# Recurrence of a hybrid trunk on Trainium2: an empty step between scores and transposes in the common order of four chains

## The chip, the cores and the metric

One Trainium2 chip, one core of it. The metric is the device time of one execution of the whole program in microseconds (us), lower is better.

## The reference, cut to what matters

Two layers (DEPTH = 2) over 128 context tokens and 512 latent tokens, width 1024. Each layer runs a normalisation with modulation, three parallel head groups (2-D neighbourhood attention, a bidirectional RWKV-7 recurrence, windowed attention), an output projection, and an expert-choice feed-forward with 16 experts. The change touches only the order in which the recurrence is run:

```python
def rwkv_step(s, inp):
    decay, kk, kka, k, v, r = inp
    sa = jnp.einsum('dbhvk,dbhk->dbhv', s, -kk)
    s = s * decay[..., None, :] + sa[..., None] * kka[..., None, :] + v[..., None] * k[..., None, :]
    return s, jnp.einsum('dbhvk,dbhk->dbhv', s, r)
...
    s_fin, o = lax.scan(rwkv_step, s0.astype(F32), xs)     # 2 directions, 4 heads, 64x64 state each
    y = jnp.transpose(o[:, 0] + o[::-1, 1], (1, 0, 2, 3))
```

## The kernel before, in words

All tokens (640) are handled as NT = 5 tiles of 128. The kernel does not scan token by token: within a tile it builds the scores of keys, queries and removal vectors against each other, inverts a triangular 64x64 block system by LEVELS = 5 doubling levels, and then carries the state over to the next tile.

The recurrence is split into four chains. Chain c = 2b + p is direction b (unit b, forward or backward) and head pair p; chains 0 and 1 share the unit 0, chains 2 and 3 the unit 1. One tile of one chain is a list of 18 steps, `RW_STEPS` (L309):

- S, the scores (TensorE, L856), whose results VectorE multiplies by masks into SBUF (L1357, L1358, L1360; the semaphore value is called "masked");
- T, transposes of keys and values (TensorE L866, copied out by ScalarE L618). They go into the same two PSUM banks as the scores, and so wait for "masked". GpSimd's three mask products (L471, L474, L477) wait for it too, and belong to T;
- F, the first block factor (L874, ScalarE L622);
- Y and Z for each of the five levels: Y (L886) is copied by ScalarE (L625) and used by Z (L896), which VectorE adds (L1367); the next Y waits for that add. GpSimd (L480) prepares a masked operand for the next Y;
- W, U, V, R: right-hand sides and solutions (L903 and L906, L917, L925), each copied by ScalarE (L629, L633). With R come two pieces of work for another purpose, the modulation of a later stage: a transpose (L840) and a product with a weight piece that was streamed in (L832), with a ScalarE copy (L601). Only tiles 0 to 3 have these (16 pieces a layer);
- O, output and new state (L932 to L940), with VectorE's L1374 to L1378, and L1322, which scales the state for the next tile. The next S of the same chain waits for the new state.

Once per tile and unit VectorE computes the decays for the next tile in three pieces: "sums" (L1336 to L1338), "products" (L1341 to L1343) and "factors" (L1346 to L1349). Between sums and factors ScalarE takes the exponentials (L610, L611, L614). `RW_AHEAD` attaches these to steps of the unit's second chain: sums behind Y of level 0, products behind Z of level 0, factors behind Y of level 1.

`RW_ORDER` (L312 to L319) is the common order. It runs in rounds t; in round t chain c does its step t - `RW_START[c]`, chains in the order 0, 1, 2, 3, and after the last step of a tile goes to the first of the next. TensorE, VectorE, ScalarE and GpSimd each walk through this same list (L843, L1325, L604, L462), each issuing what it has for a step and passing over steps for which it has nothing. Every engine keeps to that order, so that an instruction that waits holds up everything behind it on its engine. In what follows S0 is the step S of chain 0, Z2_3 the step Z of level 2 of chain 3, and so on. With offsets 0, 4, 9, 13 and 18 steps, these rounds of a tile (counted from a round in which chain 0 begins a tile) matter below:

```
round  0: S0, U1, Y3_2, Y1_3 + factors of unit 1     round  8: Z2_0, Z0_1 + products of unit 0, O2, W3
round  1: T0, V1, Z3_2, Z1_3                         round  9: Y3_0, Y1_1 + factors of unit 0, S2, U3
round  7: Y2_0, Y0_1 + sums of unit 0, R2, Z4_3      round 10: Z3_0, Z1_1, T2, V3
round 16: R0, Z4_1, Y2_2, Y0_3 + sums of unit 1      round 17: O0, W1, Z2_2, Z0_3 + products of unit 1
```

Of the kernel before, what the change touches and what calls it, by code (L numbers as in the profile page):

```python
# [115 lines left out]
LEVELS = 5  # L116
# [42 lines left out]
def program(nc, io):  # L159
    with ExitStack() as ctx:  # L160
# [145 lines left out]

        RW_STEPS = ["S", "T", "F"] + [x for i in range(LEVELS) for x in (("Y", i), ("Z", i))] + ["W", "U", "V", "R", "O"]  # L309
        RW_AHEAD = {("Y", 0): "sums", ("Z", 0): "products", ("Y", 1): "factors"}  # L310
        RW_START = (0, 4, 9, 13)
        RW_ORDER = [(b, 0, 0, step) for b in range(2) for step in RW_AHEAD.values()]  # L312
        for t in range(NT * len(RW_STEPS) + RW_START[-1]):
            for c in range(4):
                n, k = divmod(t - RW_START[c], len(RW_STEPS))
                if 0 <= n < NT:
                    RW_ORDER.append((c // 2, c % 2, n, RW_STEPS[k]))
                    if RW_STEPS[k] in RW_AHEAD and c % 2 and n + 1 < NT:
                        RW_ORDER.append((c // 2, 0, n + 1, RW_AHEAD[RW_STEPS[k]]))  # L319

# [1350 lines left out]
```

How the kernel before makes its waits and increments, by code:

```python
        @block.sync  # L356
        def _(sp):
            for dst, src in ((cst[:, :], io["cst"]), (xT[:, :, :], io["xT"]), (condT[:, :, :], io["cond"])):
                sp.dma_start(dst, src).then_inc(sem["boot"], 16)
            for l in range(LAYERS):
                for g in range(4):
                    sp.wait_ge(sem[f"used{g}"], l * INCS[f"used{g}"] + 1)
                sp.dma_start(par[:, :], io["par"][l]).then_inc(sem["par_in"], 16)
                for i in range(ADA_FIRST):
# [3 lines left out]
                def piece(name, i):  # L369
                    nonlocal n
                    late = min(max(n - STREAM + 1 - RW_PIECES, 0), ADA_LATE)
                    if 0 < late and n - STREAM - RW_PIECES < ADA_LATE:
                        sp.wait_ge(sem["rw_mod"], l * INCS["rw_mod"] + 4 * late)
                    elif n >= STREAM:
                        sp.wait_ge(sem["stream_used"], l * INCS["stream_used"] + n - STREAM + 1 - late)
                    sp.dma_start(stream[:, n % STREAM, :, :], io[name][l, i]).then_inc(sem[f"stream{n % STREAM}"], 16)
                    n += 1
                for i in range(RW_PIECES):
                    if i == STREAM:
                        sp.wait_ge(sem["h_part"], l * INCS["h_part"] + KD)
                        sp.dma_start(state[:, 0:3:2, :, :], io["state"][l]).then_inc(sem["state_in"], 16)
                    piece("w_in", W_IN_PIECES - RW_PIECES + i)
                for i in range(STREAM):
```

## Time and profile before

| | us |
|---|---|
| time, median of 3 runs (lowest, highest) | 3027.39 (3014.69, 3042.88) |
| the profiled execution, its own time | 3012.86 |
| its span in the profile | 3010.8 |
| TensorE busy in the span | 2759.3 (92%) |
| VectorE, ScalarE, GpSimd busy | 811.6, 642.5, 287.3 |
| mean granted TensorE clock | 0.92 of full speed |

The profile comes from one execution. The recurrence runs from about 153 to 403 us in the first layer and from about 1641 to 1892 in the second; the rest is projections, attention and experts. Each layer's recurrence shows the same pattern to within some tenths of a microsecond, so that one is read in detail.

A line of the timeline has: start, duration, engine, source line, operation, tiles, shapes, how many instructions were merged, and in brackets the idle time of the engine before it with what ended it. A TensorE duration is longer than the distance to the next start, since matmuls are pipelined; what a step costs is read from start to start. A float32 matmul of the code shows as two to four records.

### The profile page before, as it was taken

To read this page: it belongs to the slowest core of one execution; us is meant where nothing else is said; L and a number is where in the kernel's file an instruction comes from. 1 tells how busy PE (TensorE), PEld (TensorE's weight loads), DVE (VectorE), ACT (ScalarE), POOL (GpSimd) and SP (SyncE) were. 2 spreads that over 40 slices of the span, in tenths; PEclk is the share of its full clock that TensorE was granted. 3 is DMA by queue.
4 is the path that set the end of the run, shared out by engine and by line. 5 is a ranking of instruction groups with operands and counts; after the bars stand their busy time and mean duration, and the time that the engine had idled before them with its cause. 6 is when DMAs were issued, how large, how long until landed. Compare 5 with 4: busy or idle time off the path is not lost.

```text
span 3010.8 us, 47763 instructions
## 1 busy us (share of the span) xinstructions
PE 2759.3 (92%) x19722; PEld 1439.8 (48%) x19722; DVE 811.6 (27%) x2198; ACT 642.5 (21%) x1408; POOL 287.3 (10%) x492
## 2 busy tenths in 40 slices
PE   6978999899969999999997889998998699999998
PEld 3567775576522333333354777655764233333333
DVE  1365441224130111111134564313332201111112
ACT  3223224324120000000032332243332010000000
POOL 0022200133000000000000222002320000000000
PEclk9979899659979999999998899995699899999999
DMA  5112213001249888888641122210012698888884
GB/s 233 56 44 86 86 51 99 32 1 56 84 146 375 325 325 323 323 326 315 233 170 42 58 100 73 74 62 32 1 71 84 231 377 322 317 332 325 314 322 164
DMA packets 131809, 526.22 MB, mean 175 GB/s; under 512 B 11136, under 2 KB 15744, under 8 KB 121024
## 3 DMA queue, kind: packets, MB, share of 16 engines
q1 hardware_dynamic: 127968, 511.05, 45.1%
q0 software_dynamic: 3680, 12.85, 1.3%
q8 instruction: 122, 2.00, 0.3%
q14 instruction: 39, 0.32, 0.0%
HBM read 513.11 MB, written 10.75 MB: 174 GB/s over the span
## 4 chain that ended last, share of the span: by engine, by line
PE 81%; DVE 10%; SPq 3%; DMA 2%; issue 2%; ACT 1%; POOL 1%; DVEq 0%; POOLq 0%
PE psum L1161 23%; PE psum L1172 12%; PE psum L798 5%; PE psum L1094 5%; PE psum L1206 4%; PE psum L1071 4%; PE psum L997 3%; PE psum L896 2%; PE psum L1060 2%; PE psum L1024 2%; SPq L400 1%; PE psum L832 1%; PE psum L886 1%; DVE arena L1360 1%; PE psum L866 1%
## 5 line engine op out<-in xcount | busy, mean ns | idle before, releaser
L1161 PE MATMUL psum<-arena 128*64 128x512 f32 x3072 | 705.7, 601 | 1.7 <-ACT arena L692 1.7
L1161 PEld LDWEIGHTS psum<-arena 128*64 128x64 f32 x3072 | 204.7, 137 | 481.4 <-issue 479.6
L1172 PE MATMUL psum<-arena 128*32 128x512 f32 x3072 | 369.4, 598 | 0.0
L1557 DVE TENSOR_TENSOR arena<-arena,psum 128x1024 f32<-128x1024 f32 x16 | 19.5, 1221 | 1001.1 <-PE psum L1172 1001.1
L1172 PEld LDWEIGHTS psum<-arena 128*32 128x32 f32 x3072 | 80.1, 109 | 270.8 <-issue 270.8
L997 PE MATMUL psum<-hT,stream 128*128 128x512 f32 (+1 forms) x640 | 176.2, 434 | 1.4 <-DMA stream<-in_w_in 1.3
L798 PE MATMUL psum<-hT,stream 128*128 128x128 f32 (+1 forms) x576 | 162.8, 444 | 4.0 <-ACT hT L554 4.0
L1094 PE MATMUL psum<-mixT,stream 128*128 128x128 f32 (+1 forms) x512 | 143.2, 439 | 0.0
L1206 PE MATMUL psum<-arena 128*128 128x512 f32 x256 | 138.5, 623 | 4.9 <-issue 3.6
L997 PEld LDWEIGHTS psum<-hT,stream 128*128 128x128 f32 x640 | 98.1, 191 | 78.4 <-issue 76.5
L1071 PE MATMUL psum<-arena 128*64 128x128 f32 x672 | 134.2, 351 | 0.0
L1563 DVE SCALAR_TENSOR_TENSOR xT<-psum,mod,xT 128x512 f32<-128x512 f32 x128 | 96.2, 751 | 117.6 <-PE psum L1207 112.9
L798 PEld LDWEIGHTS psum<-hT,stream 128*128 128x128 f32 x576 | 89.4, 194 | 76.6 <-issue 73.3
L663 ACT ACTIVATE arena<-arena 128x384 f32<-128x384 f32 (+4 forms) x120 | 71.4, 595 | 241.9 <-DVE arena L1460 241.9
L896 PE MATMUL psum<-arena 64*64 64x64 f32 x2880 | 119.7, 231 | 1.1 <-ACT arena L625 1.1
L518 POOL DMA_INDIRECT mixT<-hrows,arena x16 | 15.2, 951 | 1092.1 <-PE psum L1139 835.8
L504 POOL TENSOR_TENSOR arena<-arena 128x384 f32<-128x384 f32 (+2 forms) x120 | 94.0, 783 | 216.9 <-DVE arena L1466 216.9
L1367 DVE TENSOR_TENSOR arena<-arena,psum 128x256 f32<-128x256 f32 (+1 forms) x200 | 74.6, 390 | 143.1 <-PE psum L896 141.3
L896 PEld LDWEIGHTS psum<-arena 64*64 64x64 f32 x2880 | 105.6, 143 | 15.5 <-issue 12.1
L711 ACT COPY arena<-psum 128x512 f32<-128x512 f32 x16 | 9.4, 586 | 479.3 <-PE psum L1172 479.3
L1071 PEld LDWEIGHTS psum<-arena 128*64 128x64 f32 x672 | 97.1, 176 | 27.6 <-issue 24.3
L1094 PEld LDWEIGHTS psum<-mixT,stream 128*128 128x128 f32 x512 | 78.9, 192 | 62.5 <-issue 62.3
(272 smaller groups left out, 3253.8 us busy)
## 6 DMA issues: line engine op xcount, KB each, us to landing
arena<-in_w_gate SPq DMA_DIRECT2D x128, 1024.0 KB, 6.6
arena<-in_w_up SPq DMA_DIRECT2D x128, 1024.0 KB, 6.7
arena<-in_w_down SPq DMA_DIRECT2D x128, 1024.0 KB, 6.7
stream<-in_ada_w SPq DMA_DIRECT2D x32, 1024.0 KB, 4.8
stream<-in_w_in SPq DMA_DIRECT2D x24, 1024.0 KB, 4.9
arena<-in_ada_w SPq DMA_DIRECT2D x16, 1024.0 KB, 12.5
stream<-in_w_out SPq DMA_DIRECT2D x8, 1024.0 KB, 5.1
hrows<-mixT SPq DMA_DIRECT2D x10, 512.0 KB, 2.6
```

Of the source, the lines that this page charges most:

```text
L504: nc.gpsimd.tensor_tensor(Pb[:, n % 3, 0:w], Pb[:, n % 3, 0:w], stats[:, n % 4, 2:3].to_broadcast([P, w]), ALU.mult)\
L663: A(Pb[:, n % 3, 0:w], Ssb[:, n % 2, 0:w], ACT.Exp, scale=-1.0, bias=stats[:, n % 4, 0:1], accum_out=stats[:, n % 4, 1:2]).then_inc(sem["a ...
L798: last = mm(bank(2 * (q % 2), 2)[:, lo:hi], stream[:, s, k, (q % 2) * P:(q % 2 + 1) * P], hT[:, k, lo:hi], start=k == 0, stop=k == KD - 1)
L896: last = mm(bz[q, P * h + HD * a:P * h + HD * (a + 1)], *((d, y), (y, d))[a], start=True, stop=True)
L997: last = mm(bank(2 * (c % 3), 2)[:, lo:hi], stream[:, s, k, j * P:(j + 1) * P], hT[:, k, lo:hi], start=k == 0, stop=k == KD - 1)
L1071: last = mm(bank(4 + n % 2)[hb:hb + HD, 0:P], v, PT[:, n % 2, P * i:P * i + P], start=i == 0, stop=i == len(vs) - 1)
L1094: last = mm(bank(2 * (c % 2), 2)[:, lo:hi], stream[:, s, k, j * P:(j + 1) * P], mixT[:, k, lo:hi], start=k == 0, stop=k == KD - 1)
L1161: mm(bank(y + f)[64 * e:64 * e + 64, :], x[:, k, 64 * e:64 * e + 64], ring[:, slots[e], kk, 512 * f:512 * f + 512], start=k == 0, stop=k = ...
L1172: last = mm(bank(y_c)[32 * g:32 * g + 32, :], x_c(k, e), ring[:, slots[e], kk, 512 * f:512 * f + 512], start=k == 0, stop=k == KD - 1)
L1206: mm(bank(6 + k % 2), ye[:, k * P:(k + 1) * P], selT_lat, start=True, stop=True)
L1367: V.tensor_tensor(flat[:, :, part], flat[:, :, part], z[:, :, part], ALU.add).then_inc(done, 1)
L1563: V.scalar_tensor_tensor(xT[:, k, 0:LAT], bank(6 + k % 2), mod[:, 40 + k, 0:1], xT[:, k, 0:LAT], ALU.mult, ALU.add)
```

## The change

An empty step "masking" is put between S and T, which makes a tile 19 steps, and the four chains start 5 steps apart in place of 4, 5 and 4 (the distance from chain 3 to the next tile of chain 0 goes from 5 to 4). No engine has anything to do for the empty step. No instruction is added or taken away; each engine's list is in another order.

```diff
-        RW_STEPS = ["S", "T", "F"] + [x for i in range(LEVELS) for x in (("Y", i), ("Z", i))] + ["W", "U", "V", "R", "O"]
+        RW_STEPS = ["S", "masking", "T", "F"] + [x for i in range(LEVELS) for x in (("Y", i), ("Z", i))] + ["W", "U", "V", "R", "O"]
         RW_AHEAD = {("Y", 0): "sums", ("Z", 0): "products", ("Y", 1): "factors"}
-        RW_START = (0, 4, 9, 13)
+        RW_START = (0, 5, 10, 15)
```

The rounds of a tile in the new order (a dash is the empty step):

```
round  0: S0, W1, Z2_2, Y0_3 + sums of unit 1        round 10: Y3_0, Z0_1 + products of unit 0, S2, W3
round  1: - , U1, Y3_2, Z0_3 + products of unit 1    round 11: Z3_0, Y1_1 + factors of unit 0, - , U3
round  2: T0, V1, Z3_2, Y1_3 + factors of unit 1     round 12: Y4_0, Z1_1, T2, V3
round  3: F0, R1, Y4_2, Z1_3                         round 13: Z4_0, Y2_1, F2, R3
round  4: Y0_0, O1, Z4_2, Y2_3                       round 14: W0, Z2_1, Y0_2, O3
round  5: Z0_0, S1, W2, Z2_3                         round 15: U0, Y3_1, Z0_2, S3
round  6: Y1_0, - , U2, Y3_3                         round 16: V0, Z3_1, Y1_2, -
round  7: Z1_0, T1, V2, Z3_3                         round 17: R0, Y4_1, Z1_2, T3
round  8: Y2_0, F1, R2, Y4_3                         round 18: O0, Z4_1, Y2_2, F3
round  9: Z2_0, Y0_1 + sums of unit 0, O2, Z4_3
```

## Rows read from the trace of the kernel before

**Rows 1.** Busy time by stretch, first layer: from one T0 to the next.
```profile
202.95:249.98 47.03, 41.55 (x832) 33.54 (x833) 27.77 (x77) 15.10 (x58) 13.22 (x28) 0.96 0.26 92
249.98:295.48 45.50, 40.02 (x832) 32.75 (x833) 27.76 (x77) 15.09 (x58) 13.23 (x28) 1.00 0.28 95
295.48:345.50 50.02, 44.55 (x832) 35.54 (x832) 27.74 (x77) 15.18 (x58) 13.24 (x28) 0.89 0.24 86
```

**Rows 2.** Waits of TensorE, 150 to 405 us; the last row 1638 to 1893.
```profile
PE psum L866 <- DVE arena L1360: 28.9, 20, 7.3
PE psum L856 <- issue: 2.8, 3, 0.9
...
PE psum L866 <- DVE arena L1360: 29.1, 20, 7.3
```

**Rows 3.** Timeline, TensorE: first instructions of T1, T2, T0, T1, S2, T2, T3.
```profile
171.75 1.54 PE L866 MATMUL psum<-cst,arena 64*128 64x64 f32 x12 [1.20 <-DVE arena L1360]
...
183.82 0.89 PE L866 MATMUL psum<-cst,arena 64*128 64x64 f32 x12 [2.74 <-DVE arena L1360]
...
249.98 0.89 PE L866 MATMUL psum<-cst,arena 64*128 64x64 f32 x12 [2.14 <-DVE arena L1360]
...
260.18 0.89 PE L866 MATMUL psum<-cst,arena 64*128 64x64 f32 x12 [0.56 <-DVE arena L1360]
...
270.02 1.14 PE L856 MATMUL psum<-arena 64*128 64x256 f32 x8 [0.94 <-issue]
...
273.57 0.89 PE L866 MATMUL psum<-cst,arena 64*128 64x64 f32 x12 [1.11 <-DVE arena L1360]
...
283.89 0.89 PE L866 MATMUL psum<-cst,arena 64*128 64x64 f32 x12 [0.64 <-DVE arena L1360]
```

**Rows 4.** Timeline, TensorE: a Y, a Z, an S in a row; an O.
```profile
188.42 0.45 PE L886 MATMUL psum<-arena 64*64 64x64 f32 x8
188.70 0.63 PE L896 MATMUL psum<-arena 64*64 64x64 f32 x16
189.26 1.14 PE L856 MATMUL psum<-arena 64*128 64x256 f32 x8
190.33 0.38 PE L917 MATMUL psum<-arena 64*64 64x64 f32 x3
...
254.88 0.34 PE L932 MATMUL psum<-arena 128*64 128x64 f32 x4
...
255.70 0.43 PE L940 MATMUL psum<-arena 64*64 64x128 f32 x4
```

**Rows 5.** Timeline, VectorE: sums, products, factors begin; an add; masking; O.
```profile
147.69 0.88 DVE L1336 TENSOR_TENSOR_SCAN arena<-cst,arena 128x128 f32<-128x128 f32 x2
...
149.53 0.73 DVE L1341 TENSOR_SCALAR arena<-arena,par,small 128x128 f32<-128x128 f32 x2
...
151.22 0.42 DVE L1346 SCALAR_TENSOR_TENSOR arena<-arena 128x256 f32<-128x256 f32 x1
...
193.93 0.42 DVE L1367 TENSOR_TENSOR arena<-arena,psum 128x256 f32<-128x256 f32 x1 [1.54 <-PE psum L896]
...
248.23 0.42 DVE L1357 TENSOR_TENSOR arena<-psum,cst 64x256 f32<-64x256 f32 x1
...
248.97 0.96 DVE L1360 TENSOR_TENSOR arena<-psum,cst 128x768 f32<-128x768 f32 x1
...
268.88 0.16 DVE L1374 TENSOR_TENSOR mod<-psum,par 128x4 f32<-128x4 f32 x1
```

**Rows 6.** Timeline, TensorE and ScalarE: an R, exponentials behind sums, R's copy.
```profile
264.04 0.44 PE L917 MATMUL psum<-arena 64*64 64x64 f32 x4
...
264.82 0.20 ACT L610 ACTIVATE arena<-arena 128x2 f32<-128x2 f32 x1 [0.91 <-DVE arena L1338]
...
265.95 0.24 ACT L633 COPY arena<-psum 64x128 f32<-64x128 f32 x1
```

**Rows 7.** Timeline, TensorE: one of the waits as the chains run out.
```profile
396.63 0.45 PE L886 MATMUL psum<-arena 64*64 64x64 f32 x8 [0.41 <-DVE arena L1367]
```

## The prediction, made before the change was run

> **What bounds the kernel now.** I read the page first: 92% TensorE, and of the chain that ended last 81% TensorE, 10% VectorE. That average mixes stages, so I took the busy time by stretch for the recurrence alone, then TensorE's waits there, then the timeline around each wait. In a tile at full clock (granted clock 1.00) the stretch from T0 to T0 is 45.50 us, of which TensorE is busy 40.02 and VectorE 27.76 (61%) [rows 1]. The rest is five waits: 2.14 before T0, 0.56 before T1, 0.94 before S2, 1.11 before T2, 0.64 before T3 [rows 3], together 5.39, and 45.50 - 5.39 = 40.1 us of TensorE work. The two other full tiles have the same work at a mean clock of 0.96 and 0.89 and last 47.03 and 50.02 [rows 1]. Over a layer T waits 28.9 us in 20 waits for VectorE's masking; 7.3 of them is the very first, with nothing else to run. S2 waits 0.94 three times, 2.8 [rows 2]. So the recurrence is bound by TensorE's own work with some 12% of bubbles, and the waits of T are nearly all of them. The change aims at these: at most (28.9 - 7.3) + (29.1 - 7.3) = 43.4 us, 1.4% of the time.
>
> **What the change adds and removes.** No instruction, no DMA, no byte. TensorE's 40.1 us per tile stay. Only waits can change, and the order's start and end. A wait goes only if what it waited for is really ready; so for each place I lay out TensorE's, VectorE's and ScalarE's lists in the new order with durations of the rows. Distances from start to start [rows 4]: Y 0.28, Z 0.56, S 1.07, U 0.17 to 0.2 (beside its neighbour), O about 1.1 (254.88 to 255.70, and 0.28 more for its last product); W has 16 records like Z: 0.6; F 8 like Y: 0.28; T 0.82 (its 0.89 less the overlap of 0.07 that S shows). V as U. VectorE [rows 5]: sums 1.84, products 1.69, factors (four instructions at the same 0.46) 1.84; masking 1.70 (248.23 to 249.93); an add 0.45 with its gap; O's work until S may start 1.1 (268.88 to 270.02, S2's start in rows 3). From the end of TensorE's step to VectorE's start 0.2. ScalarE: exponentials 1.1 behind the sums [rows 6]; a copy 0.3.
>
> **Place 1, round 0 to 2, where T0 waited 2.14.** Before, the cause was not the masking alone: products of unit 1 (round 17) lie ahead of it in VectorE's list. With the old order my layout gives 2.4 for this wait, measured 2.14, so I take 0.3 off below. New order, S0 starting at 0: S0 ends 1.07, masking 1.2 to 2.9, add of Z2_2 to 3.35, and only then the sums of unit 1, to 5.2; exponentials to 6.3. TensorE: W1 to 1.7, Z2_2 2.25, Y0_3 2.55, U1 2.75; Y3_2 needs the add: 3.4, a wait of 0.65. Z0_3 follows, T0 starts at 4.2 without a wait (masked at 2.9) and ends 5.05. But ScalarE's copy of U1 stands behind the exponentials of the sums (their order: W1, Y0_3, exponentials, U1): 6.6, and V1 needs it: a wait of 1.6. That ScalarE holds copies behind these exponentials is seen before too: R is issued at 264.04, its copy starts at 265.95, behind exponentials that themselves waited for VectorE's L1338 [rows 6]. Sum 2.25, less 0.3: 1.95 in place of 2.14. The wait moves from T0 to V1. In the old order the sums of unit 1 stood in round 16, with no masking ahead.
>
> **Place 2, rounds 9 to 13, where S2 waited 0.94 and T2 1.11.** The old order by the same layout gives 1.15 + 1.4 = 2.55, measured 2.05: 0.5 off. New order, counted from the end of Z2_0: VectorE add 0.65, sums 2.5, O2 3.6, the state's scaling and Z4_3 4.15, Z0_1 4.6, products 6.3, masking of S2 8.0, Z3_0 8.45, factors 10.3, Z1_1 10.75. It is never free. TensorE: Y0_1, O2, Z4_3, Y3_0, Z0_1 end at 2.5; S2 waits until 3.6 (1.1) and ends 4.7; W3, Z3_0, Y1_1, U3 end 6.35; Y4_0 needs the add of Z3_0, behind S2's masking: 8.5, a wait of 2.15; Y4_0, Z1_1, T2, V3, Z4_0 end 10.65, and Y2_1 waits 0.2. Sum 3.45, less 0.5: 2.95 in place of 2.05. The old order had the sums two rounds earlier than O2's work; now sums, O2, products and masking of S2 come in one run of VectorE.
>
> **Places 3, 4 and 5.** T1 no longer waits, but in round 5 the add of Z2_3 stands behind the masking of S1: S1's end + 0.14 + 1.70 + 0.45 = 2.3, against W2, Z2_3, Y1_0, U2 = 1.65: Y3_3 waits 0.65, where T1 waited 0.56. T3's 0.64 goes entirely: behind S3 come V0, Z3_1, Y1_2 and the long R0 before anything needs VectorE. New is a little before S0: O0 now stands in the round before it, with Z4_1, Y2_2 and F3 (0.84) between, against 0.2 + 1.1: 0.4 (before, Z0_3, W1 and Z2_2 lay there). A full tile: 1.95 + 2.95 + 0.65 + 0 + 0.4 = 5.95 in place of 5.39, +0.55; three such tiles: +1.7.
>
> **The first and the last tile, and the ends.** First tile: T1 1.20, T2 2.74 [rows 3], T3 0.64 (as in the others), now about 0.6 at T1 (Z1_0 lies before it), some 2.9 at Z3_0 and Y4_0, 0: 4.6 to 3.5, -1.1. The last tile has no sums, products or factors behind it: place 2 gives S2's masking and the add, 2.3, against 1.65: 0.6, where T2 waited 0.4; with T3's 0.64 gone and the rest as above about -0.3. The end: chain 3 runs alone for five rounds in place of four, and each step alone waits for its own copy or add (one of them, 0.41, in [rows 7]; seven such before, which I put at 2.4 in all). W3 is now alone and stands behind O2's work and the add of Z4_3 on VectorE: 0.2 + 1.1 + 0.3, less Z4_3's 0.28, 1.3 of wait; two more short waits of 0.3 come in the rounds with two chains: +1.9. Per layer +1.7 - 1.1 - 0.3 + 1.9 = +2.2; two layers +4 us.
>
> The sum is made against the profiled execution: 3012.9 + 4 = 3017. That execution lies near the lowest of the three runs (3014.69), 0.5% under the median 3027.39. On the median the same +4 gives **3031**. A measurement of this kernel can tell about 1% (30 us) from no change; this forecast is "the same".
>
> **Bounds.** The waits of places 1 and 2 rest on VectorE's and ScalarE's order, not on a row of the new kernel. From below they are zero (if sums and copies find room after all): all 43.4 us of T's waits and perhaps S2's 5.6 are gained, 2978. From above, my layout has been 0.3 to 0.5 too high per place, not too low; doubled new waits (5.95 to 9 per tile) would be +3 x 3 x 2 = +18 on top. I take the layout, since it reproduced the old waits.
>
> **A rule of the Trainium skill.** The Trainium skill, "TensorE: Matmul & The Clock Gate", Part 1 (engine queue depths), says that ScalarE and VectorE take their instructions strictly first in, first out, while TensorE can only pull weight loads forward. By it the copy of U1 cannot pass the exponentials nor the add of Z3_0 the masking; were it false, places 1 and 2 would vanish and the time would be that of the first rival. It is the reason why a wait moved off TensorE's T is not thereby gone.
>
> **Rivals.**
> (a) The waits vanish: the empty step gives masking a full round and nothing else is late. -43.4: 2984. For it: VectorE is only 61% busy [rows 1], and masking is what all T waits name [rows 2]. Against: VectorE's work comes in bursts, and of T0's 2.14 a part was the products ahead of the masking. Half of it (say places 1 and 3 free, 2 as laid out) would be near 3005, still within 1%.
> (b) The slower side: a round costs what it costs. If a round's length is set by turnarounds of the chains (copy or add, then the next step) and not by TensorE's work, one more round per tile and two more at the end are paid in full: 7 rounds a layer at 45.50 / 18 = 2.53 us, 17.7, twice: +35, 3062. It decides wherever the three remaining steps of a round with the empty one are shorter than a turnaround of about 0.7 us (0.2 + 0.45). Against it: rounds 1, 6, 11, 16 still hold 0.8 to 1.1 us of other chains' steps, and the bubbles are 12%.
> (c) The clock. The two slower tiles, 0.96 and 0.89, cost 1.53 and 4.52 us over the third, though their waits are the same [rows 1]. If the new, otherwise spread waits leave the clock at its upper level, up to 6 us a layer come back: 3019; if they lower it more often, as much is lost: 3043.
>
> **How the numbers follow.** My layout, with (c) either way: 0.80. (a) in full or near it: 0.12. (b): 0.05; 0.03 for other. Beyond 1% faster (under 2997) lies (a), with its 0.12. Slower by over 1% (over 3058): (b) and a part of the doubled waits: 0.06. The range: the median of the runs itself spreads from 3015 to 3043, (c) adds 12 and (a) by half lies at 3005: 2998 to 3048.
>
> **What would show it.** In the new profile: waits of L866 for L1360 fall from 28.9 to near 8 to 9 a layer (the first, a bit at the first T1). In their place: L925 (V1) behind ScalarE's L629/L633, 1.3 to 1.6 once per tile; L886 (Y) behind VectorE's L1367, about 0.6 three times and 2.1 once per tile; L856 near 1.0 plus 0.4 per tile. A full tile at clock 1.00 from T0 to T0: 45.5 to 46.5 us. The recurrence ends within 5 us of where it ended. TensorE's busy time stays at 2759 but for the clock. Wrong is the forecast if L866's waits go and no wait of L886 and L925 comes (then (a), tile near 41), or if many waits of 0.2 to 0.5 are scattered over all steps (then (b), tile near 48).

## The result, and the profile after

The changed kernel takes 3044.72 us (median of 20 runs, 3037.18 to 3062.06); the kernel before, over its 20 runs, 3029.30 (3009.85 to 3042.88). The ratio is 1.0055, interval 1.0036 to 1.0074: 11 to 22 us slower, half a per cent. The forecast was 3031, "the same", with +4 us for the change itself, and a range of 2998 to 3048. So the sign and the class came out, the size of the change did not: 15 us between the medians in place of 4.

The first view is TensorE's waits in the first layer's recurrence of the changed kernel, 150 to 420 us (waiting line, released by, us in total, times, longest); it answers to [rows 2].

```profile
PE psum L886 <- DVE arena L1367: 11.9, 20, 1.6
PE psum L856 <- issue: 8.1, 16, 1.3
...
PE psum L866 <- DVE arena L1360: 7.3, 1, 7.3
PE psum L925 <- ACT arena L633: 7.0, 5, 1.7
PE psum L903 <- DVE arena L1367: 2.4, 3, 0.9
PE psum L896 <- ACT arena L625: 2.0, 4, 0.8
```

The change does what it says: of T's 20 waits one is left, the 7.3 us at the very start, and 21.6 us of waits are gone. In their place stand waits of Y (L886) for VectorE's adds, of S (L856), of V (L925) for a ScalarE copy. The S lines carry "issue" as the reason of their wait, since the profile names no releaser there; by the program S waits for the new state, which VectorE's L1322 makes. Here the waits are in time order over one full tile (timeline, TensorE; the number in brackets is the idle time before the line):

```profile
243.29 1.14 PE L856 MATMUL psum<-arena 64*128 64x256 f32 x8 [0.52 <-issue]
...
246.54 0.45 PE L886 MATMUL psum<-arena 64*64 64x64 f32 x8 [0.39 <-DVE arena L1367]
...
249.93 0.33 PE L925 MATMUL psum<-arena 64*64 64x64 f32 x2 [1.66 <-ACT arena L633]
...
259.63 1.14 PE L856 MATMUL psum<-arena 64*128 64x256 f32 x8 [0.29 <-issue]
...
262.88 0.45 PE L886 MATMUL psum<-arena 64*64 64x64 f32 x8 [0.39 <-DVE arena L1367]
...
272.13 1.14 PE L856 MATMUL psum<-arena 64*128 64x256 f32 x8 [1.26 <-issue]
...
276.38 0.45 PE L886 MATMUL psum<-arena 64*64 64x64 f32 x8 [1.38 <-DVE arena L1367]
...
278.95 0.69 PE L886 MATMUL psum<-arena 64*64 64x64 f32 x8 [0.45 <-DVE arena L1367]
...
288.15 1.14 PE L856 MATMUL psum<-arena 64*128 64x256 f32 x8 [0.30 <-issue]
```

Read from the top: S0, Y3_2, V1, S1, Y3_3, S2, Y4_0, Y2_1, S3. They sum to 6.64 us, where the tile of before had 5.39 [rows 3].

Next the busy time by stretch, each from one V1 to the next, which is one full tile (columns: stretch, length, busy us and count of TensorE's matmuls, weight loads, VectorE, ScalarE, GpSimd, then granted clock, DMA share, GB/s); it answers to [rows 1].

```profile
201.25:249.93 48.68, 42.04 (x832) 34.07 (x832) 28.75 (x77) 15.21 (x59) 13.56 (x28) 0.96 0.25 89
249.93:302.77 52.84, 46.20 (x833) 37.09 (x833) 28.76 (x77) 15.25 (x59) 13.55 (x28) 0.87 0.25 82
302.77:354.13 51.36, 44.71 (x832) 35.86 (x833) 28.69 (x77) 15.23 (x59) 13.79 (x28) 0.90 0.24 84
```

Length less TensorE's busy time is 6.64, 6.64 and 6.65: the waits are the same in each tile. What differs is busy time for the same 832 matmuls: 42.04, 46.20, 44.71, and 40.02 in the tile of before at clock 1.00 [rows 1]. No full tile of the changed kernel keeps the clock at 1.00 in this execution. One product that R has, L832, shows both levels (2.4 and 1.2 GHz). From the timeline of the kernel before, the same line in two tiles:

```profile
253.03 1.07 PE L832 MATMUL psum<-stream,silu 128*32 128x256 f32 x16
...
299.38 1.93 PE L832 MATMUL psum<-stream,silu 128*32 128x256 f32 x16
```

In the changed kernel six of the first layer's sixteen take 1.93 or 1.94 us: each time behind V1's wait (203.39, 252.73, 306.39, 357.75, all within 3.7 us of V1) and in two of three tiles behind those of Y4_0 and Y2_1 (281.56, 333.07). In the kernel before it is four.

The whole recurrence of the first layer, from its first S to the first line behind it, before and then changed:

```profile
153.07:405.00 251.93, 214.43 (x4081) 174.15 (x4081) 134.95 (x367) 74.36 (x281) 65.75 (x140) 0.89 0.20 69
```

```profile
151.40:415.05 263.65, 221.49 (x4080) 178.98 (x4081) 139.18 (x367) 74.30 (x281) 67.49 (x140) 0.88 0.19 66
```

Both layers together: 504.0 us before, 528.6 changed, +24.6 (the prediction had allowed 5 us for the end of a layer's recurrence; here it is 11.7 longer in the first), of which TensorE's idle time is +9.1 (75.1 to 84.2) and its slower matmuls +15.5. The profiled executions differ by more than the medians (3055.37 against 3012.86 us): the one of before was 16 us under its median, the one of the changed kernel 11 over. Outside the recurrence, where the change moves nothing, the two differ by another 18 us, and there the clock differs too: the 100 us that begin 207 us behind the end of the second layer's recurrence, in the attention, had a granted clock of 0.69 before (2100 to 2200 us) and 0.58 in the changed kernel (2129 to 2229). I take that part as differing from run to run: over the 20 runs of the changed kernel the time follows the mean granted clock, 3037.18 us at 0.917 and 3062.06 at 0.908, some 2.8 us for each 0.001.

### The profile page after: what moved, and what is told of

Same layout as the page of the kernel before. It is cut to its first block, busy times and chain, and to the rows that moved or that the text cites. A ratio compares the mean times of both kernels' runs of the same rounds, so it can differ in the third digit from the quotient of the medians.

```text
span 3053.3 us, 47769 instructions
## 1 busy us (share of the span) xinstructions
PE 2791.6 (91%) x19722; PEld 1461.4 (48%) x19722; DVE 818.9 (27%) x2198; ACT 641.5 (21%) x1408; POOL 291.4 (10%) x492
## 4 chain that ended last, share of the span: by engine, by line
PE 81%; DVE 10%; SPq 3%; DMA 2%; issue 2%; ACT 1%; POOL 0%; DVEq 0%; POOLq 0%
PE psum L1161 23%; PE psum L1172 12%; PE psum L798 5%; PE psum L1094 5%; PE psum L1206 4%; PE psum L1071 4%; PE psum L997 3%; PE psum L1060 2%; PE psum L896 2%; PE psum L1024 2%; PE psum L886 2%; SPq L400 1%; PE psum L832 1%; PE psum L856 1%; PE psum L1038 1%
## 5 line engine op out<-in xcount | busy, mean ns | idle before, releaser
L1071 PE MATMUL psum<-arena 128*64 128x128 f32 x672 | 140.8, 365 | 0.0
L896 PE MATMUL psum<-arena 64*64 64x64 f32 x2880 | 131.7, 233 | 4.4 <-ACT arena L625 4.4
L896 PEld LDWEIGHTS psum<-arena 64*64 64x64 f32 x2880 | 111.9, 146 | 9.3 <-ACT arena L625 6.2
L886 PE MATMUL psum<-arena 64*64 64x64 f32 x1600 | 91.9, 237 | 24.6 <-DVE arena L1367 23.6
```

Source lines behind the costliest of these rows:

```text
L886: last = mm(by[q, HD * h:HD * (h + 1)], g.X[q, 2 * p + h, :], g.DD[q, 2 * p + h, 0, :], start=True, stop=True)
L896: last = mm(bz[q, P * h + HD * a:P * h + HD * (a + 1)], *((d, y), (y, d))[a], start=True, stop=True)
L1071: last = mm(bank(4 + n % 2)[hb:hb + HD, 0:P], v, PT[:, n % 2, P * i:P * i + P], start=i == 0, stop=i == len(vs) - 1)
```

## The experiments

Times are medians of 5 to 12 runs (the changed kernel: 20), with the kernel before on the same chip beside them; ratios are against that, intervals 95%. "Recurrence" is both layers' stretches as above, from the profiled execution, and idle is its length less TensorE's busy time (none is given where dead matmuls fill a wait). The changed kernel's runs are from another set than those of e1 to e10: the kernel before stood at 3029.30 beside it and at 3022.94 to 3024.66 beside the others. A difference between the changed kernel and an experiment, given below as one of medians, is therefore some 5 us smaller when each is taken against the kernel before beside it.

| kernel | time us | ratio to before (interval) | recurrence | idle | clock in it |
|---|---|---|---|---|---|
| before | 3022.94 to 3029.30 | | 504.0 | 75.1 | 0.89 |
| changed | 3044.72 | 1.0055 (1.0036, 1.0074) | 528.6 | 84.2 | 0.88, 0.87 |
| e1 step, old offsets | 2978.05 | 0.9837 (0.9807, 0.9867) | 461.1 | 45.0 | 0.92 |
| e2 new offsets, no step | 3055.03 | 1.0091 (1.0056, 1.0125) | 533.0 | 81.8 | 0.84, 0.85 |
| e3 changed, sums earlier | 3014.37 | 0.9957 (0.9935, 0.9980) | 501.2 | 66.8 | 0.88 |
| e4 e3, unit 0's products later | 2989.59 | 0.9897 (0.9865, 0.9930) | 472.4 | 58.7 | 0.93 |
| e5 changed, waits filled | 3023.61 | 0.9991 (0.9970, 1.0012) | 505.0 | | 0.93 |
| e6 e1, products and factors later | 2956.27 | 0.9766 (0.9735, 0.9796) | 437.5 | 30.0 | 0.94 |
| e7 changed, last offset 14 | 3022.28 | 0.9986 (0.9962, 1.0010) | 514.8 | 65.3 | 0.86 |
| e8 before, products and factors later | 2990.58 | 0.9881 (0.9839, 0.9924) | 471.7 | 56.3 | 0.93, 0.92 |
| e9 e6, first wait filled | 2956.92 | 0.9786 (0.9761, 0.9812) | 436.0 | | 0.95 |
| e10 before, T0's wait filled | 3010.14 | 0.9960 (0.9942, 0.9978) | 491.2 | | 0.93, 0.92 |

**The change taken apart: e1 and e2.**

The cuts of the code below are shortened, and the remarks behind # are mine.

```diff
-        RW_START = (0, 5, 10, 15)     # changed kernel
+        RW_START = (0, 4, 9, 13)      # e1, with the empty step
```

> The empty step alone, with the old offsets 0, 4, 9, 13 (and so 6 steps from chain 3 to the next tile of chain 0). Theory Q (the wait moved, because where sums, products and factors lie beside masking and O on VectorE and ScalarE changed): with the old offsets the sums of unit 0 come in round 8 ahead of nothing, those of unit 1 in round 17, so no copy of U1 is caught behind exponentials; I lay out some 1.2 us before T0, 1.05 before T2 and two waits of 0.1, about 2.5 us a full tile in place of 5.39 before and 6.65 in the changed kernel: 3010 to 3018 us. Theory R (a round costs what it costs, one more a tile): five more rounds a layer than before at 2.53 us, 3054 us.

2978.05 us: 46 us faster than before, 32 us under the forecast's lower end. A stretch of one tile, and TensorE's waits in it:

```profile
220.03:263.76 43.73, 41.69 (x832) 34.61 (x832) 28.04 (x77) 15.38 (x58) 13.86 (x28) 0.96 0.28 99
```

```profile
PE psum L866 <- DVE arena L1360: 3.0, 3, 1.1
```

Three waits are in the list since it takes in both ends; a tile has two, 0.94 and 1.10, so 2.04 us where 2.5 was laid out and 5.39 stood before. Theory R, by which an extra round costs, is refuted: e1 has five more rounds than the kernel before. Idle time falls by 30.1 us, and busy time by 12.8 although no matmul went: the clock in the recurrence rises from 0.89 to 0.92.

```diff
-        RW_START = (0, 4, 9, 13)      # kernel before
+        RW_START = (0, 5, 10, 15)     # e2, 18 steps
```

> The offsets 0, 5, 10, 15 alone, 18 steps (3 steps from chain 3 to the next tile of chain 0). Theory Q: sums of unit 1 stand again in the round of S0, behind its masking, so V1 waits about 1.4 to 1.7 us once a tile for the copy of U1 although there is no empty step; T0, T1, T3 wait some 0.4 each, S2 and T2 together 2.0; waits of 5.5 to 6 us a tile, 3030 to 3042 us. Theory R: two more rounds a layer at 2.53 us than before, 3040 us, with no wait of V1. The two differ in the wait of L925 for L633, not in the time.

3055.03 us: slower than the kernel before, and 13 us over the forecast's upper end. Whether it is slower than the changed kernel is not settled, since the two intervals overlap. V1 does not wait. The exponentials hold up another step, F0, whose copy of T0's result stands behind the exponentials:

```profile
PE psum L866 <- DVE arena L1360: 14.2, 11, 7.3
PE psum L874 <- ACT arena L618: 9.6, 5, 2.2
```

```profile
258.27 0.27 PE L874 MATMUL psum<-cst,arena 64*64 64x64 f32 x2 [2.22 <-ACT arena L618]
```

The place of the wait was laid out wrongly, its cause rightly: ScalarE's exponentials (L614) begin at 256.75, T0's copy (L618) at 257.67, F0 at 258.27. By the sign written down beforehand, V1's wait, this run would have spoken for theory R; it is e1 that refutes R. And idle time does not explain the time: it is 2.4 us less than in the changed kernel, with a recurrence 4.4 us longer, at a granted clock of 0.84 and 0.85. So the new offsets are the harm, and the step by itself is the gain; together the harm wins.

**What in the offsets does the harm: e3, e4, e7.** e3 and e4 keep the changed kernel's step and offsets and only move VectorE's common work (one table for each unit, the loop takes `RW_AHEAD[c // 2]`).

```diff
-        RW_AHEAD = {("Y", 0): "sums", ("Z", 0): "products", ("Y", 1): "factors"}
+        RW_AHEAD = ({"F": "sums", ("Z", 0): "products", ("Y", 1): "factors"},       # e3
+                    {"T": "sums", ("Z", 0): "products", ("Y", 1): "factors"})
+        RW_AHEAD = ({"F": "sums", ("Y", 1): "products", ("Y", 2): "factors"},       # e4
+                    {"T": "sums", ("Z", 0): "products", ("Y", 1): "factors"})
```

> The changed kernel with the sums (and the exponentials behind them) taken earlier: behind F of chain 1 for unit 0, behind T of chain 3 for unit 1. Products and factors stay. Theory Q: the wait of L925 (V1, 1.65 us a tile) goes, the wait of S2 falls from 1.26 to about 0.3, Y4_0's 1.38 stays; S0 perhaps 0.4 more; about 4.3 us of waits a tile in place of 6.65: 3025 to 3032 us. Theory R: the rounds are as many as in the changed kernel: 3045 us.

3014.37 us, 30 less than the changed kernel. No wait of L925 is left in the tile, S2 waits 0.29, Y4_0 keeps its wait (1.39):

```profile
265.37 1.14 PE L856 MATMUL psum<-arena 64*128 64x256 f32 x8 [0.29 <-issue]
...
269.62 0.45 PE L886 MATMUL psum<-arena 64*64 64x64 f32 x8 [1.39 <-DVE arena L1367]
```

> As e3, and for unit 0 the products behind Y of level 1 and the factors behind Y of level 2, so that neither lies ahead of the masking of S2 or of the add of Z3_0. Theory Q: Y4_0's wait falls from 1.38 to 0.3 to 0.7 and Y2_1's 0.46 goes; about 3 us of waits a tile: 3016 to 3024 us. Theory R: 3045 us. Under both the granted clock may move the single run by 10 us either way.

2989.59 us, another 25 less. Y4_0's wait is now 0.28 and Y2_1's 0.32. Both are faster than forecast. From e3 to e4 the recurrence is 28.8 us shorter and idle time only 8.2; the rest goes with the clock, 0.88 to 0.93. With step, offsets and rounds untouched, some 50 us lie in where sums, products and factors stand (55 between the medians): this settles it for places 1 and 2 of the prediction.

```diff
-        RW_START = (0, 5, 10, 15)
+        RW_START = (0, 5, 10, 14)     # e7
```

> The changed kernel with the last offset 14 in place of 15 (4 chains at 0, 5, 10, 14), so that the sums of unit 1 come one round ahead of S0 and not behind its masking. Theory Q: V1's wait (1.65) goes, in its place some 0.8 before U1 and 0.5 before Y3_2; S2's 1.26 and Y4_0's 1.38 stay as they are: about 5.5 us of waits a tile in place of 6.65: 3032 to 3040 us.

3022.28 us. One step of one offset, which puts the sums of unit 1 a round ahead of S0, is worth some 20 us (22 between the medians, 18 with each against the kernel before beside it). V1's wait is gone, U1 waits as laid out, and Y4_0 longer than laid out:

```profile
224.96 0.45 PE L886 MATMUL psum<-arena 64*64 64x64 f32 x8 [1.76 <-DVE arena L1367]
...
248.37 0.44 PE L917 MATMUL psum<-arena 64*64 64x64 f32 x4 [0.80 <-ACT arena L629]
```

What the layout missed is S2: its wait, expected to stay at 1.26, is 0.59, and a full tile has 4.3 us of waits where 5.5 were laid out. Of the 19 us of idle time that went, the profiled execution shows 14 in its recurrence; the rest was lost to a clock of 0.86. The median, 10 us under the forecast's lower end, does not show that loss.

**The clock: e5, e10, e9.** e5 is the changed kernel with dead matmuls ahead of two waits (their result is used by nothing).

```diff
+                def filler(by, count):
+                    for _ in range(count):
+                        mm(by[:, 2 * P:3 * P], ones, ident, start=True, stop=True)
...
+                        if i == LEVELS - 1 and c == 0 and n_:       # Y of level 4, chain 0
+                            filler(by, 5)
...
+                        if c == 1 and n_ < NT - 1:                  # V, chain 1
+                            filler(chain_banks(2)[1], 6)
```

> The changed kernel with dead matmuls (ones by identity, 128 columns) into an unused part of PSUM just ahead of its two longest waits: six ahead of V of chain 1 (wait 1.65 us), five ahead of Y of level 4 of chain 0 (1.38 us). They should end before what is waited for, so the order and the length of the waits stay; only TensorE isn't idle in them. Theory C (part of the loss is TensorE's clock, which falls when it idles): the granted clock in the recurrence rises from 0.875 towards 0.92 or more, and up to 10 to 20 us come back: 3025 to 3035 us. If the clock has nothing to do with these waits: 3045 us or, with some of the dead work late, up to 3055.

3023.61 us: 21 us faster than the changed kernel (16 with each against the kernel before beside it; the intervals of the ratios do not overlap), with more work in it. The chain of waits on VectorE and ScalarE is as long as it was (S2 still waits 1.27, Y2_1 0.46). The filled waits are as long as before too, from S2 to Y4_0 and from Y3_2 to V1:

```profile
219.96 1.13 PE L860 MATMUL psum<-arena 64*128 64x256 f32 x8 [1.27 <-issue]
...
222.76 1.38 PE L845 MATMUL psum<-cst 128*128 128x128 f32 x10
224.21 0.45 PE L892 MATMUL psum<-arena 64*64 64x64 f32 x8
...
244.51 0.45 PE L892 MATMUL psum<-arena 64*64 64x64 f32 x8 [0.39 <-DVE arena L1375]
...
247.90 0.33 PE L933 MATMUL psum<-arena 64*64 64x64 f32 x2
```

Line numbers are higher by some lines here, and L845 is the dead work. S2 to Y4_0 is 4.25 us, as in the changed kernel (272.13 to 276.38), and Y3_2 to V1 is 3.39 in both. What changed is the clock, 0.93 where it was 0.88:

```profile
150.87:403.36 252.49, 220.72 (x4169) 181.41 (x4169) 139.34 (x367) 74.24 (x281) 67.07 (x140) 0.93 0.20 69
```

The recurrence of both layers lasts 505.0 us in place of 528.6, although this profiled execution was the slowest of its twelve (3046.03 us): its loss lies outside the recurrence. So a wait of 1.4 to 1.7 us in this stream of small matmuls costs in two ways: its own time, and slower matmuls behind it.

e10 puts eight such matmuls ahead of T0 in the kernel before (`if c == 0 and n_: filler(chain_banks(2)[1], 8)`).

> The kernel before with eight dead matmuls ahead of T of chain 0 in tiles 1 to 4 (the wait of 2.14 us, which stays as it is). Theory C: the waits of the kernel before cost clock as well, of which the stretches at 0.96 and 0.89 speak; both go to about 1.00, 5 to 6 us a layer: 3010 to 3015 us against 3025. If only the changed kernel's waits lower the clock: 3025 us.

3010.14 us, 13 us faster, as forecast; its runs are in another set than those of the changed kernel, and its ratio, 0.9960, is to the kernel before beside it. The tile that stood at 0.89 [rows 1] now has 0.97 over the same stretch:

```profile
295.48:345.50 50.02, 46.54 (x906) 37.61 (x904) 28.56 (x79) 16.05 (x62) 14.20 (x31) 0.97 0.24 86
```

From T0 to T0 the three full tiles last 47.07, 45.49 and 47.02 us, where they lasted 47.03, 45.50 and 50.02 [rows 1]: the whole gain is in the third, and the forecast that the first would go to 1.00 too did not come true. The kernel before pays for the clock too.

e9 puts fourteen ahead of the very first T of a layer in e6.

> e6 with fourteen dead matmuls (ones by identity, 128 columns) ahead of the very first T of each layer, where TensorE idles 7.3 us for VectorE's masking. Theory C (idling lowers TensorE's clock): the first steps behind it, which ran at the lower level (a Z of 16 records took 1.05 us in place of 0.56), run at full clock; some 5 to 7 us a layer, 2942 to 2948 us. If the clock is not set by this idling: 2956 us, with the same clock of 0.94 in the recurrence.

2956.92 us against 2956.27: nothing gained. The dead matmuls did not last as long as the wait:

```profile
153.82 4.41 PE L845 MATMUL psum<-cst 128*128 128x128 f32 x28
...
161.15 0.89 PE L872 MATMUL psum<-cst,arena 64*128 64x64 f32 x12 [2.92 <-DVE arena L1366]
```

T itself (0.89) then ran at full clock, the next Z (1.12 for 16 records) at the lower level again: with few chains there are waits between the steps. By the expectation, this is the outcome laid out for a clock that this idling does not set; the faster T speaks against so plain a reading, and the run decides neither. That a longer filler would hold the clock wasn't tried.

The sum of the waits does not order the clock. Over 200 to 340 us of the profiled executions e4 idles 10.2 us, in waits of at most 0.52, at a granted clock of 1.00; e8 (below) idles 10.0 us, in waits of up to 1.07, at 0.96. e3, with one wait of 1.38 a tile, has 0.93, and e7, with one of 1.76, has 0.88. But the kernel before, with 2.14, has 0.95 over 200 to 345 us, so the longest wait alone does not order it either. These are one execution of each kernel.

**A version that beats both: e8 and e6.** The same table for both units, in the order of before (e8) and with the empty step at the old offsets (e6).

```diff
-        RW_AHEAD = {("Y", 0): "sums", ("Z", 0): "products", ("Y", 1): "factors"}
+        RW_AHEAD = {("Y", 0): "sums", ("Y", 1): "products", ("Y", 2): "factors"}
```

> The kernel before (18 steps, offsets 0, 4, 9, 13) with products behind Y of level 1 and factors behind Y of level 2. Theory Q: T0's wait falls from 2.14 to about 1.1 (masking's own length, with 0.75 us of other steps ahead of T), T1 and T3 keep 0.56 and 0.64, T2 about 0.6 in place of 1.11, S2's 0.94 falls to 0.3: about 3.2 us of waits a tile in place of 5.39: 3005 to 3012 us. What is left is what only an empty step can hide.

2990.58 us. Without an empty step T0 waits 0.99, T1 0.56, T3 0.65, about as laid out, T2 1.06 and not 0.6, and S2 not at all: 3.26 us a tile where 3.2 was laid out. T waits 22.2 us in the layer in place of 28.9. It is 14 us under the forecast's lower end, the clock again (0.93 and 0.92 for 0.89).

> The empty step with the old offsets (e1) and, for both units, products behind Y of level 1 and factors behind Y of level 2, so that products lie behind the masking and not ahead of it. Theory Q (VectorE's order beside masking sets the waits): the two waits that e1 has left, 0.94 and 1.10 before T, go to under 0.3 together: idle time of TensorE in the recurrence falls by some 14 us over both layers, with the clock 2958 to 2968 us. If it was the number of rounds or VectorE's total work that made them, they stay: 2978 us.

2956.27 us, 68 us (2.3%) faster than the kernel before, 2 us under the forecast's lower end. From 195 to 300 us TensorE has no wait that the profile lists. A stretch of it, and the recurrence of the first layer:

```profile
220.00:260.00 40.00, 39.91 (x832) 33.28 (x832) 27.73 (x76) 15.31 (x58) 13.28 (x28) 1.00 0.31 108
...
152.92:371.64 218.72, 203.71 (x4080) 169.04 (x4081) 135.48 (x367) 74.77 (x281) 65.87 (x140) 0.94 0.22 79
```

Of the 15.0 us idle that are left 7.3 are the first T and the rest the start and the end with few chains. Here the empty step has what I had given rival (a): a full round for the masking, with nothing else ahead of it on VectorE.

## Why the prediction was right in kind and short in size

- **That T's waits go and others come: right.** L866's 28.9 us became 7.3, and the rival (a), at 2984, fell. So did (b): e1 has five more rounds a layer than the kernel before and is 46 us faster.
- **Place 1**, forecast 0.65 at Y3_2 and 1.6 at V1, less 0.3, with 0.4 at S0: measured 0.39, 1.66 and 0.52. The mechanism is in the timeline of VectorE and ScalarE: masking of S0 ends at 246.16, VectorE's add follows, the sums until 248.48, ScalarE's exponentials from 248.51, U1's copy (L633) at 249.64, V1 at 249.93. e3 took the sums away and V1's wait went.

```profile
245.20 0.96 DVE L1360 TENSOR_TENSOR arena<-psum,cst 128x768 f32<-128x768 f32 x1
...
246.08 0.41 DVE L1367 TENSOR_TENSOR arena<-arena,psum 128x256 f32<-128x256 f32 x1
246.41 0.94 DVE L1336 TENSOR_TENSOR_SCAN arena<-cst,arena 128x128 f32<-128x128 f32 x2
...
247.92 0.56 DVE L1338 TENSOR_TENSOR arena<-arena 128x256 f32<-128x256 f32 x1
...
248.72 1.01 ACT L614 ACTIVATE arena<-arena 128x256 f32<-128x256 f32 x3
...
249.64 0.24 ACT L633 COPY arena<-psum 64x128 f32<-64x128 f32 x1
```

- **Place 2**, forecast 1.1, 2.15 and 0.2, together 3.45, less 0.5: measured 1.26, 1.38 and 0.45, together 3.1. VectorE's list runs as laid out: sums until 271.25, O2's work and the state, products, masking of S2, and only then the add for Y4_0, which starts at 276.38. e3 shortened S2's wait, e4 then Y4_0's.

```profile
270.56 0.69 DVE L1338 TENSOR_TENSOR arena<-arena 128x256 f32<-128x256 f32 x1
...
272.06 0.22 DVE L1322 TENSOR_TENSOR arena<-arena 128x64 f32<-128x64 f32 x1
...
273.95 0.42 DVE L1343 TENSOR_TENSOR arena<-arena 128x256 f32<-128x256 f32 x1
...
275.06 0.94 DVE L1360 TENSOR_TENSOR arena<-psum,cst 128x768 f32<-128x768 f32 x1
...
275.92 0.40 DVE L1367 TENSOR_TENSOR arena<-arena,psum 128x256 f32<-128x256 f32 x1
```

- **Places 3 to 5**: Y3_3 0.65 forecast, 0.39 measured; T3's wait gone, as said. What I missed are 0.3 us each before S1 and S3: only S0's neighbours in the round were weighed against O's work, though O stands one round ahead of S in all four chains (before S1 the filling steps come to 1.12 us against 1.3). The tile's sum was forecast as 5.95 and is 6.64.
- **First tile and end**: first tile 3.5 forecast, 3.4 measured (0.39, 0.85, 1.65, 0.47). The end was short by some tenths. Idle time per layer: +2.2 forecast, +4.6 measured; of the 2.4 more, 2.1 are the three full tiles.
- **The step that failed is the clock.** The sum took it as even ("with (c) either way", 0 us) and left it to a rival of 6 us a layer in either direction, whose slower side, 3043, is near the measured 3044.72. That nearness is in part luck: it adds 12 us of clock to 4 of waits, where 9 of waits and some 6 of clock were measured. Of the 15.4 us between the medians 9.1 are idle time; the other 6 fit the clock, and in the profiled executions, which lie further apart, it is 15.5. [rows 1] showed that the clock falls in some tiles and not in others at the same waits; it did not show that the waits are a cause. That they are is shown by e5 and e10: the same waits on VectorE and ScalarE, filled, give 16 to 21 us back in the changed kernel and 13 in the kernel before. More waiting in each tile was therefore likely to cost clock, and 0 was too low for this term.
- **The rule of the Trainium skill** ("TensorE: Matmul & The Clock Gate", Part 1, queue depths), first in first out on ScalarE and VectorE: the trace agrees. U1's copy (L633 at 249.64) starts behind the exponentials (L614 from 248.72), though U1's product was done on TensorE at 246.15.

Open: in which tiles the clock falls. From tile to tile the waits repeat to 0.01 us, the clock does not, and no run here shows what decides it at this length of wait.

## What to carry to other kernels

In an order that every engine walks in step, a wait belongs to the list of the engine that releases it, not to the step that shows it: before giving a step a free round, look at what else stands ahead of its releaser in that round, and move that first. When offsets of pipelined chains change, lay out each engine's list around every step again; here one offset moved by one step was worth some 20 us, while e1's empty rounds cost nothing. Count a wait of 1 to 2 us in a stream of small matmuls as more than its length, since slower matmuls may follow it.

## What the runs showed of the hardware that was not expected

- Dead work can pay: 44 dead matmuls a layer made the changed kernel 16 to 21 us faster (3044.72 to 3023.61 between the medians), at a granted clock of 0.93 in place of 0.88 in its recurrence.
- Waits of 1.4 to 2.2 us, with TensorE busy between them, went with the lower level in parts of the tile: L832 at 1.93 us in place of 1.07. With waits of 0.94 and 1.10 (e1) the clock still shows 0.96 in a tile; with none (e6) 1.00, and also with nine waits of at most 0.52 (e4, 1.00 over 200 to 340 us), though e4's tile idles as long as e8's, which has 0.96.
- In twenty executions of the changed kernel the time follows the mean granted clock, 25 us between 0.917 and 0.908.
